# Moving one weight part's slices behind the rows of u in an S5 block

**Profile.** The page is one execution under the profiler, slowest core; times in us unless marked ns, Lnnn a source line. Parts: engine busy times, 40 slices in busy tenths (PEclk is TensorE's granted clock), DMA queues, the critical chain, the costliest instruction groups (busy, mean ns, idle before and its releaser), DMA issues. The chain is left out here.

```text
span 1126.3 us, 24477 instructions
## 1 busy us (share of the span) xinstructions
PE 954.4 (85%) x10334; PEld 668.2 (59%) x10334; DVE 547.2 (49%) x1136; ACT 329.9 (29%) x722; POOL 213.7 (19%) x234
## 2 busy tenths in 40 slices
PE   4799898899989779989845775795999999999994
PEld 0785686666656556556425654695766665666652
DVE  7843445465646767756556046335422232322324
ACT  1443434233322212212124045433322222222222
POOL 3000000013323222323203000000013343333310
PEclk8888999999999989999887786898999999999997
DMA  9957299799999999999998579998699999999993
GB/s 365 374 229 301 98 406 341 295 404 407 409 409 408 410 405 329 405 411 411 410 398 335 143 267 416 356 387 320 243 377 336 412 411 408 410 409 408 408 411 142
DMA packets 112021, 400.57 MB, mean 356 GB/s; under 512 B 31901, under 2 KB 45057, under 8 KB 85673
## 3 DMA queue, kind: packets, MB, share of 16 engines
q1 hardware_dynamic: 70168, 314.49, 70.9%
q0 software_dynamic: 28208, 61.02, 14.1%
q10 hardware_dynamic: 13536, 23.50, 5.5%
HBM read 467.65 MB, written 21.36 MB: 434 GB/s over the span
## 5 line engine op out<-in xcount | busy, mean ns | idle before, releaser
L2039 DVE TENSOR_TENSOR moe_y_low<-PS,moe_y_high 128x512 fp32r<-128x512 f32 x112 | 76.8, 691 | 105.9 <-ACT moe_y_high L1901 105.6
L2094 PE MATMUL PS<-moe_slots,moe_x_high 128*128 128x256 f32 x448 | 117.4, 299 | 12.3 <-DVE moe_y_low L2039 7.1
L1901 ACT ACTIVATE moe_y_high<-PS 128x512 fp32r<-128x512 f32 x112 | 66.8, 597 | 166.3 <-PE PS L2206 166.3
L2094 PE MATMUL PS<-moe_slots,moe_x_low 128*128 128x256 f32 x448 | 111.8, 286 | 0.0
L2094 PEld LDWEIGHTS PS<-moe_slots,moe_x_high 128*128 128x128 f32 x448 | 86.9, 194 | 28.3 <-issue 21.6
L2128 PE MATMUL PS<-moe_y_high,moe_slotsT 128*128 128x512 f32 x224 | 94.5, 422 | 2.9 <-DVE moe_y_low L2039 2.9
L1889 POOL DMA_INDIRECT raw<-in_exp_gate_up,moe_extra_rows x40 | 40.1, 1001 | 263.6 <-PE PS L2158 257.5
L2128 PE MATMUL PS<-moe_y_low,moe_slotsT 128*128 128x512 f32 x224 | 89.2, 398 | 0.0
L2094 PEld LDWEIGHTS PS<-moe_slots,moe_x_low 128*128 128x128 f32 x448 | 87.3, 195 | 0.0
L2026 DVE SCALAR_TENSOR_TENSOR moe_hid<-moe_silu,moe_gate_columns,PS 128x128 f32<-128x128 f32 x56 | 19.4, 347 | 130.9 <-ACT moe_silu L1931 130.9
L1931 ACT ACTIVATE moe_silu<-PS 128x128 f32<-128x128 f32 x56 | 15.5, 277 | 228.5 <-PE PS L2158 228.5
(11 more groups left out here) (510 smaller groups left out, 2024.3 us busy)
## 6 DMA issues: line engine op xcount, KB each, us to landing
raw<-in_exp_gate_up SPq DMA_DIRECT2D x56, 1024.0 KB
moe_tile<-in_exp_gate_up SPq DMA_DIRECT2D x52, 1024.0 KB
raw<-in_exp_w_down SPq DMA_DIRECT2D x56, 512.0 KB
moe_tile<-in_exp_w_down SPq DMA_DIRECT2D x52, 512.0 KB
moe_tiles_ahead<-in_exp_gate_up SPq DMA_DIRECT2D x20, 1024.0 KB
part_slices<-in_ada_w SPq DMA_DIRECT2D x30, 512.0 KB, 3.9
G<-in_ada_w SPq DMA_DIRECT2D x26, 512.0 KB, 10.4
moe_tiles_ahead<-in_exp_w_down SPq DMA_DIRECT2D x20, 512.0 KB
```

What stands on the lines that cost most here:

```text
L1901: copy = lambda o, i: act.activation(o, i, ACT.Copy)
L2039: tt(Yl[:, at], PS[:, h, :], Yh[:, at].bitcast(F32), ALU.subtract).then_inc(s["y_low"], 1)
L2094: mm = pe.matmul(out, x[:, r, 2 * c + j, :], S[p % 2][:, r, :], start=(r == 0 and h == 0), stop=(r == 1 and h == 1), skip_group_check=True)
```

**Old kernel.**

| what | value |
|---|---|
| time, median of 3 runs | 1128.27 us (1126.82 to 1130.51) |
| the profiled execution's own time | 1128.14 us |
| its span in the profile | 1126.3 us |
| PE busy | 954.4 us (85%) |
| DVE busy | 547.2 us (49%) |
| ACT busy | 329.9 us (29%) |
| HBM over the span | 434 GB/s |
| chain that ended last | PE 34%, DMA 8%, DVE 3% of the span |

**Task.**

```python
def adaln(cvec, w, b):
    m = jax.nn.silu(cvec) @ w + b
    return [p[:, None, :] for p in jnp.split(m, 6, axis=-1)]

def s5_mixer(h, h0_fwd, h0_bwd, w_in, ...):
    u = (h @ w_in).astype(jnp.float32)
    u_g = u.reshape(bsz, n_tok, S5_GROUPS, S5_GROUP_CH)
    y_f, h_f = s5_scan(u_g, h0_fwd, ..., False)
    y_b, h_b = s5_scan(u_g, h0_bwd, ..., True)
    y = (y_f + y_b).reshape(bsz, n_tok, S5_WIDTH) + d * u
    z = jax.nn.gelu(y) @ w_out
    z_val, z_gate = jnp.split(z, 2, axis=-1)
    return (z_val * jax.nn.sigmoid(z_gate)), h_f, h_b

x = layer_norm(DEEPNORM_ALPHA * x + g_m * out, ln_mix_g[l], ln_mix_b[l])
```

**Patch.** Slices 0 to 7 are no longer asked for at the head of the block but behind the last rows of u. Slices 0 to 3 land in the room of the state columns (`XN`), 4 to 7 and 8 to 11 in two parts of `G`. Their products move from before the into-state product to behind the turning of Z, into another PSUM bank. Slices 8 to 11 are asked for behind the from-state loads, and slices 8 to 15 are multiplied together after the inside product. The load of inside matrix 3 waits for u to be turned instead of for Z, and the store of the first part's rows comes behind the loads of slices 12 to 19.

```diff
-            POINTS = ((0, 8), (8, 12), (12, 16), (16, 24), (24, 32))
-            BANKS = ((7, 256), (5, 0), (3, 256), (2, 0))
+            POINTS = ((0, 8), (8, 16), (16, 24), (24, 32))
+            BANKS = ((4, 0), (5, 0), (3, 256), (2, 0))
...
-                self.slots = quarters(mem) + quarters(inside) + quarters(mem) + quarters(inside) + quarters(mem) + quarters(inside) + quarters(mem) + quarters(tail)
+                self.slots = quarters(states) + quarters(mem) + quarters(mem) + quarters(inside) + quarters(mem) + quarters(inside) + quarters(mem) + quarters(tail)
...
                     if SIDE <= x < 28:
-                        sp.wait_ge(self.used, self.after(x - SIDE))
+                        sp.wait_ge(self.used, self.after(x - SIDE if x >= 12 else x - 4))
...
-                parts = LateParts(scope, MF, N1)
+                parts = LateParts(scope, XN, MF, N1)
...
                         parts.load_bias(sp, 0)
-                        parts.load(sp, 0, 8)
                         into(0)
                         into(1)
                         rows(0)
...
                         rows(3)
-                        parts.load(sp, 8, 12)
-                        parts.store(sp, 0)
-                        parts.load_bias(sp, 1)
-                        sp.wait_ge(parts.used, parts.after(7))
+                        parts.load(sp, 0, 8)
                         sp.wait_ge(inside_taps.stored, 128)
                         for q in range(3):
                             inside(q)
+                        sp.wait_ge(u_mm, 4)
+                        inside(3)
                         sp.wait_ge(z_mm, 8)
-                        inside(3)
                         for j in range(RING):
                             sp.dma_start(raw[j][:, :].rearrange("p (a x) -> p a x", a=3), f_d[:, 3 * j:3 * j + 3, :]).then_inc(f_landed[j], 16)
+                        parts.load(sp, 8, 12)
+                        sp.dma_start(N1[:, :].rearrange("p (a x) -> p a x", a=4), f_d[:, 12:16, :]).then_inc(f_landed[4], 16)
+                        parts.load_bias(sp, 1)
                         sp.wait_ge(in_mm, 1)
                         parts.load(sp, 12, 16)
-                        sp.dma_start(N1[:, :].rearrange("p (a x) -> p a x", a=4), f_d[:, 12:16, :]).then_inc(f_landed[4], 16)
+                        parts.load(sp, 16, 20)
+                        parts.store(sp, 0)
                         sp.wait_ge(parts.stored, 32)
                         part_gate(sp, 6, gate_landed[1][0], norm.gate)
-                        parts.load(sp, 16, 20)
...
                         chunks(3)
-                        parts.tensor(pe, 0)
...
                             bank = z_bank(h)
-                            if h == 3:
-                                pe.wait_ge(parts.ready, 1)
...
                             mm.then_inc(zt_mm, 1)
+                        pe.wait_ge(z_ready[0], 1)
+                        parts.tensor(pe, 0)
...
                         parts.tensor(pe, 1)
-                        parts.tensor(pe, 2)
...
-                        parts.tensor(pe, 3)
+                        parts.tensor(pe, 2)
...
-                        parts.tensor(pe, 4)
+                        parts.tensor(pe, 3)
...
-                        parts.scalar(act, 0)
                         for h in range(0, 8, 2):
...
                             act.wait_ge(z_ready[e], 4)
+                        act.wait_ge(parts.used, 4)
...
                                 copy(columns[lo:lo + 64, :, at], src[lo:lo + 64, :]).then_inc(xn_ready, 1)
+                            if j == 10:
+                                parts.scalar(act, 0)
```

More of the change, by code:

```diff
@@ L1581, in build, with __init__ @@
         class LateParts:
-            POINTS = ((0, 8), (8, 12), (12, 16), (16, 24), (24, 32))
-            BANKS = ((7, 256), (5, 0), (3, 256), (2, 0))
-            def __init__(self, scope, inside, tail):
+            POINTS = ((0, 8), (8, 16), (16, 24), (24, 32))
+            BANKS = ((4, 0), (5, 0), (3, 256), (2, 0))
+            def __init__(self, scope, states, inside, tail):
                 mem = G[:, :, :, :].rearrange("p a r d -> p (a r d)")
                 quarters = lambda ap: [ap[:, D * x:D * x + D] for x in range(4)]
-                self.slots = quarters(mem) + quarters(inside) + quarters(mem) + quarters(inside) + quarters(mem) + quarters(inside) + quarters(mem) + quarters(tail)
+                self.slots = quarters(states) + quarters(mem) + quarters(mem) + quarters(inside) + quarters(mem) + quarters(inside) + quarters(mem) + quarters(tail)
                 self.rows = sb("late_part_rows", [P, 256], F32, scope)
```

**Outcome.** About level: a run takes 0.46% less time than it did.

| | before | after |
|---|---|---|
| time, median of 20 runs each | 1130.35 us | 1126.49 us |
| lowest and highest | 1125.66 to 1134.27 us | 1120.53 to 1128.57 us |
| ratio after / before | | 0.9954 (95% interval 0.9939 to 0.9968) |
| the profiled execution's own time | 1128.14 us | 1120.53 us |
| its span | 1126.3 us | 1118.7 us |

The change makes the kernel faster by 0.46%, about 5 us by the ratio and 3.9 us between the medians. The profiled execution of after is the quickest of its twenty, so the spans exaggerate the difference.

The account below looks back on a forecast made before the run. The order in which bytes pass through one busy DMA path was taken to bound the kernel. Earlier rows and moved products, less what is given back, were to leave about 11 us of gain: 1117 us, range 1112 to 1124.

Parts of the forecast that it names:

- The first rows: At the block's head: without 4 MB ahead, the first rows of u land by about 613; TensorE's 13 us wait goes.
- The last rows asked for near 631: In SyncE's loads: the last rows of u are asked for near 631 instead of 646.
- the slow matmuls: TensorE's matmuls after the wait for the first rows, 0.41 us instead of 0.28: some 2 us go with that wait.
- The products at the turning: Slices' products (6.4 us) run at the state's turning, where 4.38 us of waiting stood; inside product ends near 660, not 680.7.
- The bytes given back: 20 MB pass from 631 (51 us); TensorE waits for slices 12 to 15; from-state product begins near 690, not 700.1.
- The row store: Behind a backlog, it makes gate load and first output weights wait 2 us more; these land near 699.5 instead of 710.2.
- Passing on to the end: The expert stage behind the block, equally bound by transfers, takes the start as it comes: about 11 us of gain.

**Why the prediction was wrong.**

The prediction gave 1117 us, 11 us of gain. Measured were 1126.49 against 1130.35 us, ratio 0.9954 (0.9939 to 0.9968). The direction was right, and so was the new wait behind the removed one; the size was more than twice too large. Of the 9.5 us between forecast and measured time, 2.1 lie in the base: the forecast started from 1128.27 us, the median of three runs.

**Main cause.** The kernel is faster because the rows of u no longer stand behind 4 MB of weight slices: TensorE's wait for the first rows fell from 13.14 to 0.48 us, and moving that one group of loads behind the rows in the kernel before, with all else as it was, shortened the block (from its first transposes to the output projection) by 3.2 us, as much as the second of two traces of the whole change (3.4 us; the first showed 6.6). That is read from one trace each: the time of this run, 0.9982 of before (0.9951 to 1.0012), is too close to 1 to show a gain alone. The kernel is only a little faster because those bytes still have to pass before the from-state product: TensorE then waited 16.19 us for slices 8 to 11 and 6.79 us for 12 to 15, with the DMA engines full at 408 to 421 GB/s and the scan's result lying ready for 12.4 us. That the bytes set this was shown from both sides: with 3.15 million more bytes in that stretch the kernel took 1133.96 us, 7.1 us above the changed kernel on the same chip, and with 3.67 million fewer the block was 8.9 and 12.1 us shorter than in the two traces of the changed kernel. TensorE's order may have a share: with the product of slices 8 to 15 moved behind the from-state product the time was 0.9928 of before instead of 0.9954, but the intervals overlap.

**The first rows: right, within a microsecond.** They were forecast to land by about 613, just before TensorE needs them; in the first trace they ended a wait of 0.48 us at 613.81, in the second TensorE didn't wait for them.

**The last rows asked for near 631: the step that failed, mis-sized, and the largest part of the miss at the from-state product.** That is 35.8 us after the block's first transposes. The slices behind the last rows were first asked for 38.3 and 40.9 us after them in the two traces. Counted back from 631 by what the same steps took before (637.60 to 645.41, and on to 646.52), the second rows were to be there 26.9 us after the first transposes; they landed at 29.4 and 29.7. That is the whole 2.5 us of the first trace. The second trace lost another 2.2 us to the slow matmuls that were to go with the long wait: from the second rows' turning to the third's it took 10.05 us instead of 7.82. The step took 363 to 412 GB/s for the path once the slices were gone. Yet from 614 to 624 it carried 264 GB/s with a DMA share of 0.98, and the second rows landed at 623.7 and 623.4, over 9 us after they were asked for. In the second trace TensorE stood idle 2.56 us for them. So removing one wait uncovered a second one behind it, which in the trace of before could not be seen: there TensorE reached the second rows only at 637.60, without a wait. The 4 MB had not been the only traffic ahead, as the DMA view of after shows for 606 to 632 (queue, kind: packets, MB, share of 16 engines):

```profile
DMA packets 1828, 5.06 MB, mean 195 GB/s; under 512 B 291, under 2 KB 1187, under 8 KB 1443
...
q1 hardware_dynamic: 1443, 4.06, 56.0%
q0 software_dynamic: 384, 0.98, 14.0%
```

SyncE's loads (q1), an into-state matrix of 1 MB asked for just ahead of the second rows (611.94) among them, shared the engines with the stores from GpSimd's queue (q0). Which of these held the rows up, and by how much, no run separated. The Trainium skill, "DMA: Bandwidth & Descriptors", section "Queues, rings and completion order", has each DMA engine take turns between the queues, packet by packet, and consume one queue's descriptors in ring order. Both queues moved bytes in these 26 us, which agrees with the first, though totals don't show the turns; the 18.11 us from the issue of the first rows to their landing, with the slices ahead of them in the kernel before, agree with the second.

**The products at the turning: right in kind, late in time.** The inside product was forecast to end near 660 and ended at 662.84; TensorE's wait for its last matrix ended at 659.15.

**The bytes given back: right in mechanism, a little short.** From the first moved slice to slices 12 to 15 the prediction had 55 us (20 MB, 51 us at 412 GB/s, and something for the slower inside loads); the traces show 56.4 and 56.6. Then 4 us to the from-state product were forecast, and 4.2 and 4.65 measured. With the late start of the step before this adds up: from the first transposes to the from-state product 94.8 us were forecast and 98.9 and 102.1 measured, against 104.9 before, a gain of 6.0 and 2.8 us where 10 had been summed.

**The row store: right that SyncE would wait, wrong in size, and in a sum that doesn't add up.** The gate load and the first output weights were to wait 2 us more, and yet these were to land 10.7 us earlier (699.5 instead of 710.2) behind a from-state product that starts 10.1 us earlier; with the 2 us that is 702.1. SyncE did hold the gate load for the row store, from 683.82 to 693.82 in the first trace. But ScalarE took up the first output weights 10.3 and 9.1 us after the start of the from-state product in the two traces, against 10.2 before: no added wait. With the gate put behind the output weights, these landed 4.1 us earlier and the block stayed at 121.4 us, since a bias load behind the gate then came last. What the gate costs with that bias out of its way stays open.

**Passing on to the end: right within the measurement.** The 7.1 us for added bytes came through whole. Whether the expert stage takes back a us or two of a gain stays open, since its own length differs by some 3 us between two traces of one kernel.

**What to carry to other kernels.**

When a load is moved out of the way of another, its bytes are still due: add up what must pass before the next product in line, and compare that with the idle time of the path, not with the wait that disappears: here the path stood nearly empty for some 10 us before (27 GB/s from 640 to 650) and was full later. Look also at the next wait that the removed one was hiding, with the rate of that very stretch and not of a full one. And a product that starts earlier on TensorE brings less than its start moves when the one that made way must still run before the same end: with the second part's product moved behind the from-state product, the latter started 12.8 to 16.0 us earlier and the output projection only 2.8 to 5.9, as the moved product took 6.9 us there and the loads behind it cost 3.8 us more.

**What the runs showed of the hardware.**

A DMA share (the mean busy share of the core's 16 DMA engines) near 1 is no measure of the rate: in the changed kernel the path carried 264 GB/s at a share of 0.98 (614 to 624) and 421 GB/s at 1.01 (660 to 670). In the first of these stretches many of the packets are small: of 1828 packets from 606 to 632, 1187 were under 2 KB, and of 391 from 660 to 670 only 48. Whether the size makes the difference was not tested.

TensorE's matmuls fell to the 1.2 GHz level (0.41 us instead of 0.28) once in each trace of the changed kernel at this place: in the second from 625.3 to 630.2 (granted clock 0.68 from 624 to 634), right behind the wait of 2.56 us and the transposes that follow it; in the first from 616.9 to 620.2 (0.83 from 614 to 624), in the midst of a running block, though the wait ahead of that block had been only 0.48 us. In the first it cost nothing, as TensorE then still waited 0.53 us for the second rows. Removing the long wait did not keep the clock up throughout.
